# Where the gate products of an LRU tile stand in the order of TensorE's work: end of their own slot, or inside the next slot's LRU unit

## The diff under test

The gate products move from the end of their slot into the lx unit of the next slot, behind its step 0. In slots 1 to 7 the hooks of that unit move one step on: turn from in front of step 3 to in front of step 4, the two seg products from 4 and 6 to 5 and 7. Slot 0 keeps its hooks, and the gate products of tile 7 stand behind the last slot as before.

```diff
+            def gate(c):
+                pe.wait_ge(convolved, XT + c + 1)
+                pe.wait_ge(gates_landed, 16 * (c + 1))
+                pe.wait_ge(y_done, 2 * c + 2)
+                pe.wait_ge(state_read, 2 * c + 2)
+                w = (gates, gates2)[c % 2]
+                for n in range(2):
+                    pe.matmul(set1[:, 2, n * DEC:(n + 1) * DEC], w[:, n, :], lacc[:, PROMPT:T],
+                              start=True, stop=True)
+                for n, out in enumerate((set1, pair)):
+                    for k in range(2):
+                        end = pe.matmul(out[:, k, :], w[:, n, :], lacc[:, k * 512:(k + 1) * 512], start=True, stop=True)
+                    end.then_inc(gate_products, 1)
+
             def slot(c):
...
-                def gate():
...
-                products(("lx", c), u_hi, u_lo, {3: turn, 4: lambda: seg(0), 6: lambda: seg(1)})
+                hooks = {4: turn, 5: lambda: seg(0), 7: lambda: seg(1)} if c else {3: turn, 4: lambda: seg(0), 6: lambda: seg(1)}
+                if c:
+                    hooks[1] = lambda: gate(c - 1)
+                products(("lx", c), u_hi, u_lo, hooks)
                 widen()
                 outputs(0)
                 products(("ly", c), u_hi, u_lo, {3: lambda: outputs(1)})
-                gate()
 
             for c in range(NCH):
                 slot(c)
+            gate(NCH - 1)
```

## The program it belongs to

```python
lru_xc, new_lru_conv = causal_conv(lru_x, lru_conv_buf, lru_conv_w, lru_conv_b)
h, lru_hT = rg_lru(lru_xc, lru_h0, ...)
lru_out = rmsnorm(h * jax.nn.gelu(lru_y), lru_out_norm)
...
y, ssd_hT = ssd_scan(xs, dt, A, Bm, Cm, ssd_h0)          # chunks of 128 positions, state carried on

def rg_lru(x, h0, gate_a_w, gate_a_b, gate_x_w, gate_x_b, lam):
    r  = sigmoid(einsum('blhi,hij->blhj', xb, gate_a_w) + gate_a_b)     # the gate products
    ig = sigmoid(einsum('blhi,hij->blhj', xb, gate_x_w) + gate_x_b)
    log_a = -LRU_C * r * softplus(-lam)
    a = exp(log_a)
    u = sqrt(-expm1(2.0 * log_a)) * (ig * xf)
    ...                                                  # h[t] = a[t] * h[t-1] + u[t]
```

## Baseline

| | before |
|---|---|
| time, median of 3 (lowest to highest) | 2334.86 us (2334.68 to 2335.84) |
| the profiled execution: its own time, its span | 2335.35 us, 2333.6 us |
| mean granted TensorE clock | 0.989 |
| busy: PE, PEld, DVE, ACT, POOL | 97%, 95%, 44%, 19%, 32% |
| chain that ended last, by engine | PE 85%, DVE 8%, DVEq 3%, ACT 2%, issue 2% |

### Profiler output for the unedited kernel

The page is one execution under the profiler, slowest core; times in us unless marked ns, Lnnn a source line. Parts: engine busy times, 40 slices in busy tenths (PEclk is TensorE's granted clock), DMA queues, the critical chain, the costliest instruction groups (busy, mean ns, idle before and its releaser), DMA issues.

```text
span 2333.6 us, 32037 instructions
## 1 busy us (share of the span) xinstructions
PE 2271.4 (97%) x14361; PEld 2206.6 (95%) x14361; DVE 1016.3 (44%) x802; ACT 451.7 (19%) x561; POOL 741.4 (32%) x418
## 2 busy tenths in 40 slices
PE   7999999999999999999899999999999999999997
PEld 7999999999999899888677899999999999999997
DVE  6422123211324558767666676673321123212336
ACT  4100000000002226454345450121000000000102
POOL 4223332222333222433333453222333222233340
PEclk9999999999999999999899999999999999999999
DMA  4111111111113223211110422111111111111112
GB/s 147 46 46 46 46 46 50 51 46 46 46 39 107 100 74 118 85 40 41 47 32 21 164 72 94 46 46 46 46 46 46 52 48 46 46 46 46 46 55 73
DMA packets 48312, 138.87 MB, mean 60 GB/s; under 512 B 7592, under 2 KB 16296, under 8 KB 48176
## 3 DMA queue, kind: packets, MB, share of 16 engines
q1 hardware_dynamic: 47024, 135.78, 18.2%
q10 hardware_dynamic: 1152, 1.05, 0.1%
HBM read 118.19 MB, written 18.79 MB: 59 GB/s over the span
## 4 chain that ended last, share of the span: by engine, by line
PE 85%; DVE 8%; DVEq 3%; ACT 2%; issue 2%; DMA 0%; SPq 0%; ACTq 0%
PE set L554 79%; PE set L776 1%; PE set L726 1%; DVEq L1245 1%; DVE ht L1243 1%; DVE lru_conv L1151 1%; PE pair L726 1%; DVEq L1282 1%; PE pair L679 1%; PE set L679 1%; DVE xbc L1251 1%; DVEq L1260 0%; DVE state L1173 0%; DVE x L1403 0%; DVE e L1246 0%
## 5 line engine op out<-in xcount | busy, mean ns | idle before, releaser
L452 POOL TENSOR_SCALAR w_hi<-w_raw 128x1024 fp32r<-128x1024 f32 (+1 forms) x182 | 194.9, 1071 | 1371.9 <-PE set L554 1346.4
L554 PE MATMUL set<-x_hi,w_hi 128*128 128x344 f32 x2112 | 449.7, 321 | 11.9 <-DVE x_lo L1054 11.9
L554 PE MATMUL set<-x_lo,w_hi 128*128 128x344 f32 x2112 | 448.8, 321 | 0.0
L554 PE MATMUL set<-x_hi,w_lo 128*128 128x344 f32 x2112 | 446.5, 320 | 0.0
L454 POOL TENSOR_TENSOR w_lo<-w_raw,w_hi 128x1024 fp32r<-128x1024 f32 (+1 forms) x182 | 437.2, 2402 | 26.8
L554 PEld LDWEIGHTS set<-x_hi,w_hi 128*128 128x128 f32 x2112 | 356.2, 188 | 12.6 <-issue 10.5
L554 PEld LDWEIGHTS set<-x_lo,w_hi 128*128 128x128 f32 x2112 | 358.1, 189 | 0.0
L554 PEld LDWEIGHTS set<-x_hi,w_lo 128*128 128x128 f32 x2112 | 352.5, 188 | 0.0
L1050 DVE TENSOR_TENSOR up<-set,rstd 128x1032 f32<-128x1032 f32 x43 | 53.0, 1232 | 419.4 <-PE set L554 419.4
L554 PE MATMUL set<-u_hi,w_hi 128*128 128x344 f32 x864 | 201.9, 342 | 2.5 <-DVE dt_rows L1186 2.5
L554 PE MATMUL set<-h_hi,w_hi 128*128 128x344 f32 x948 | 201.2, 321 | 0.8 <-DVE h_lo L1074 0.8
(11 more groups left out here) (240 smaller groups left out, 2610.4 us busy)
## 6 DMA issues: line engine op xcount, KB each, us to landing
w_raw<-in_gate_up SPq DMA_DIRECT2D x88, 512.0 KB, 3.5
w_raw<-in_w_in SPq DMA_DIRECT2D x36, 512.0 KB, 4.3
w_raw<-in_down SPq DMA_DIRECT2D x32, 512.0 KB, 3.5
w_raw<-in_w_out SPq DMA_DIRECT2D x16, 512.0 KB, 3.7
w_raw<-in_down SPq DMA_DIRECT2D x16, 384.0 KB, 3.2
x<-in_xt SPq DMA_DIRECT2D x8, 516.0 KB, 8.6
x_kept<-x SPq DMA_DIRECT2D x8, 516.0 KB, 4.7
mixed<-power SPq DMA_DIRECT2D x8, 516.0 KB, 2.9
```

Of the source, the lines that this page charges most:

```text
L452: pool.tensor_scalar(w_hi[s][:, 0:n], w_raw[s][:, 0:n], 1.0, 0.0, ALU.mult, ALU.add)
L554: end = pe.matmul(out[:, c, 0:CH], w[s][:, k * P:(k + 1) * P], x[:, kx, c * CH:(c + 1) * CH], start=(first and n == 0), stop=(last and n = ...
```

## Expected

TensorE was taken to bound the kernel, alternating in the LRU slots with one serial VectorE chain. 2334.9 + 7.5 (ly eviction) + 4.5 (later hooks) = 2347 us, range 2339 to 2355.

## Measured

The kernel needs nearly the same time, 0.46% more.

| | before | after |
|---|---|---|
| time, median of six each (lowest to highest) | 2335.14 us (2333.27 to 2336.86) | 2345.04 us (2343.79 to 2349.15) |
| ratio to before | | 1.0046, 95% interval 1.0036 to 1.0056 |
| the profiled execution: its own time, its span | 2335.35 us, 2333.6 us | 2349.15 us, 2347.4 us |
| mean granted TensorE clock | 0.989 | 0.986 |

The kernel became slower by 9.9 us. The profiled execution after is the slowest of its six, so its trace shows some 4 us more than the median.

A forecast was written before the change was run, and what follows sets the result against it.

The forecast's parts named there:

- the eviction of ly: At slot changes: VectorE's emptying of ly now precedes TensorE's work, about 1.1 us more for each of seven, 7.5 us.
- Step 0 in front of the gate: At slot changes: step 0 of the next lx can't fill the gate's wait, since lx and ly share bank set 0.
- The step that missed: Slots 1 to 7: later second exponential and GpSimd work lengthen VectorE's chain, 0.5 to 1.0 us each, 3.5 to 7 us.
- the low clock behind the wait: Five microseconds at clock 0.50 after the wait: same cost as before, borne by lx step 0 and the gate.
- The rival of the prediction: After the wait: dense products restore the clock sooner, 2.5 us a slot, 17 us in seven, about 2330 us; faster: 0.06.

## Looking back

### Why the prediction was right in its sum and missed a step

The prediction was 2347 us (2339 to 2355); the kernel took 2345.04 us, 9.9 us more than before, ratio 1.0046 (1.0036 to 1.0056).

**The main cause is the eviction of ly, now in front of TensorE's work.** The units lx and ly of all slots write to the same three PSUM banks, and VectorE empties them of ly only behind the y update (its last step on the SSD output of a slot), for which the gate waits too. Inside the next lx the gate also waits for that eviction: in the trace after, the y update ended at 1123.72, the eviction at 1124.86, TensorE started at 1124.91. The prediction gave this 1.1 us for each of the seven changes from one slot to the next, 7.5 us. With the gate inside the unit but ahead of its step 0, and the hooks at their old steps, the order of all products is as before and the waits at the head of the unit are all that is added: TensorE idled 7.1 us more (1.4 at the first slot change, 0.94 at each of the others), and the kernel took 6.6 us more (ratio 1.0031, 1.0019 to 1.0043). With the bank freed by ScalarE ahead of the y update, the changed kernel became 10.8 us faster than the kernel before (0.9947, 0.9935 to 0.9960), although its hooks still stood one step later, and the same copy without the change gave nothing (1.0000, 0.9991 to 1.0009).

**Step 0 in front of the gate cost nothing and gave nothing.** As predicted, it could not fill the wait: with the hooks at their old steps, TensorE idled the same 29.7 us at the slot changes with the gate behind step 0 or ahead of it, and the kernel took 7.0 and 6.6 us more than before.

**The step that missed is the way by which the later hooks act, and its size.** The prediction said that ScalarE's exponential of the second segment would come too late for VectorE, that VectorE's chain would grow by this and perhaps a little by GpSimd's shifted work, and gave it 3.5 to 7 us, 4.5 in its sum. In the traces the stretch from the lx eviction to the y update grew by less than the lower bound, 3.2 us in seven slots with the change and 3.1 with the later hooks alone, and not at all with the old hooks. The start was named rightly. After, ScalarE runs without a pause from the first segment's exponential to the second's, and has one step less of lx to do it in:

```profile
1141.92 1.03 ACT L948 ACTIVATE lmat<-pair 128x1024 f32<-128x1024 f32 x1 [2.71 <-PE pair L693]
1142.97 1.28 ACT L920 ACT_TABLE_LOAD   x1
1144.27 1.07 ACT L920 ACTIVATE power<-power 128x1032 f32<-128x1032 f32 x1
1145.35 1.28 ACT L922 ACT_TABLE_LOAD   x1
1146.64 1.07 ACT L922 ACTIVATE gelu<-gelu 128x1032 f32<-128x1032 f32 x1
1147.73 1.28 ACT L948 ACT_TABLE_LOAD   x1
1149.03 1.02 ACT L948 ACTIVATE lmat<-set 128x1024 f32<-128x1024 f32 x1
```

It ends at 1150.05, and VectorE, which had been ready since 1149.57, waited 0.51 us for it. Three of the seven entries are table loads. The Trainium skill, "ScalarE: Activation LUTs", section "What ACT_TABLE_LOAD costs", gives about 1283 ns for one whatever the set; the 1.28 us of these three agree. It adds a drain of about 1380 ns to each switch, which this trace does not bear out: the next activation starts 0.01 to 0.02 us behind the load.

In four of the seven slots, however, that wait of VectorE is not what makes the y update late. The traces give for slot 3, and to within 0.02 us for slots 4 to 6, in us behind the end of lx on TensorE:

| | before | after |
|---|---|---|
| TensorE begins the SSD outputs | 1.73 | 2.27 |
| TensorE ends ly | 19.03 | 19.63 |
| VectorE begins the y update | 22.15 | 21.16 |
| GpSimd ends the weight split of the next ly | 22.91 | 23.25 |
| the y update ends | 23.45 | 23.80 |

VectorE came to the y update 1.0 us sooner than before, among others because a mask product (here of slot 4, before and after) took 1.90 us in place of 3.23:

```profile
1140.73 3.23 DVE L1261 TENSOR_TENSOR lmat<-lmat,cb 128x1024 f32<-128x1024 f32 x1
...
1150.85 1.90 DVE L1265 TENSOR_TENSOR lmat<-lmat,cb 128x1024 f32<-128x1024 f32 x1
```

But the y update ended 0.55 us behind GpSimd's weight split, as before. That split begins when TensorE is done with ly, and ly ended 0.6 us later, because the SSD outputs in front of it wait for the exponential too. So the exponential acts through TensorE and GpSimd there, for 0.35 us a slot; in slots 1, 2 and 7 VectorE's own chain is the later and grew by 0.60 to 0.66 us. No run moved the split, so this way is read from traces and not shown by an experiment.

**The clock cost more in the trace; for the median it stays open.** The prediction said that the low clock behind the wait "should cost what it did". In the profiled executions the seven slot changes lost 14.9 us to it after and 12.2 before. Where TensorE waited longest, in the last four of the seven, the step held: 10.2 us after against 10.5 before. The excess lies in the second and the third, whose wait grew from 1.93 to 2.87 us: 4.7 us were lost there after and 1.7 before. That the change brought this is not shown. Before, one of these two equal waits cost 1.7 us and the other nothing, and in the first 940 us, the same in all kernels, the traces lost between 0 and 3.4 us. Without the clock the terms are 7.0 us of eviction (the idle of the whole change less that of the later hooks alone, 28.6 less 21.6) and 3.2 us of later hooks, 10.2 together, near the 9.9 us of the medians. The profiled execution, at 2349.15 us the slowest of its six, has the lowest mean granted clock of them, 0.986 against 0.988 to 0.989; how much the clock cost in the others stays open, since only one of each kernel has a trace.

**By time alone the two halves of the change weigh the same.** With the hooks one step later and the gate at its old place the kernel took 7.0 us more (ratio 1.0029, 1.0019 to 1.0039); with the gate moved and the hooks left alone it took 7.0 us more too (1.0030, 1.0018 to 1.0041). Together they cost 9.9 us, so each adds some 2.9 us to the other. It is the traces that rank them, 7.0 us of eviction to 3.2 of later hooks. With the later hooks alone the trace lost 16.6 us to the low clock in place of 12.2; these 4.4 us and the 3.1 of the longer stretch come to 7.5, near that half's 7.0. Why the low clock cost more there than in the whole change stays open.

**The rival of the prediction, that dense products bring the clock back sooner, did not come true.** It put the low clock at 17 us for seven slot changes; the trace before had lost 12.2 us there. In the fourth slot change TensorE ran its five microseconds behind the wait at 0.50 as before, first lx's step 0, then the gate. The clock was saved only where the wait itself became shorter: with the bank freed early, waits of 1.12 and 1.66 us left it at 1.00, and over the seven slot changes 3.4 us were lost instead of 14.9.

### What to carry to other kernels

Work that is moved forward to fill a wait must have its own output buffer free at that time: look up who empties the bank, and where that stands in the other engine's order against the event that the wait is for. If it stands behind it, the move only adds the eviction to the wait; emptying the bank on an engine with time to spare, ahead of the event, is what turned this move from a loss of 9.9 us into a gain of 10.8. Check too what each hook's distance to the unit's end feeds: one step less on TensorE used up the slack of ScalarE's work between the two exponentials, while ScalarE was busy for 19% of the span. Look also at what the awaited event itself waits for: in the four long slot changes before, 3.9 of the 4.69 us had passed when GpSimd's split ended, and the y update ended 0.55 us behind it. Whether a later split would have shortened the wait was not tried. And before a difference of a few microseconds is put down to the clock, see how much its cost differs in a stretch that was not changed.

### What the runs showed of the hardware

After equal waits the clock does not always do the same. In the kernel before, two slot changes had the same wait of 1.93 us in front of the same products (the gate); three microseconds behind each wait by window, first the second slot change, then the third:

```profile
1028.00:1031.00 3.00, 3.00 (x8) 1.51 (x8) 0.67 (x1) 0.00 (x0) 1.74 (x1) 0.59 0.00 0
1071.00:1074.00 3.00, 3.00 (x11) 1.57 (x12) 0.74 (x1) 0.70 (x1) 1.81 (x1) 1.00 0.18 15
```

Once the clock fell to half, 1.2 GHz for the larger part of the window, once it stayed at 2.4. The Trainium skill, "TensorE: Matmul & The Clock Gate", part 1, says that the clock stands at half after idleness and that activity releases it, and its table names two levels, 1.2 and 2.4 GHz; the 0.50 and 1.00 of the windows in this document agree.

VectorE's y update alone took 0.69 us; beside GpSimd's weight split it took 1.30 us before and 2.64 us after. The lines of the kernel before, then those of the changed one:

```profile
1111.60 2.60 POOL L454 TENSOR_TENSOR w_lo<-w_raw,w_hi 128x1024 fp32r<-128x1024 f32 x1
1113.44 1.30 DVE L1251 TENSOR_TENSOR xbc<-xbc,e 128x512 f32<-128x512 f32 x1
...
1120.83 2.34 POOL L454 TENSOR_TENSOR w_lo<-w_raw,w_hi 128x1024 fp32r<-128x1024 f32 x1
1121.08 2.64 DVE L1255 TENSOR_TENSOR xbc<-xbc,e 128x512 f32<-128x512 f32 x1
```

It began 1.84 us behind the split's start before and 0.25 us behind it after, and both times it ended some 0.55 us behind the split's end (1114.74 against 1114.20, 1123.72 against 1123.17). The same 0.54 to 0.55 us stand in slots 3 to 6 of all seven kernels, with the update begun 0.2 to 2.2 us behind the split. The Trainium skill, "SBUF — State Buffer", section "Who interferes with whom", says that a VectorE instruction with two SBUF inputs and a GpSimd one that reads SBUF lock each other out; an update that ends at the same distance behind the split, whenever it began, agrees with that.
